# The order of VectorE's and ScalarE's work on a down block in a feed-forward over streamed weights

## The chip, the cores and the metric

One core of a Trainium2 chip runs the whole program. The metric is the device time of one execution in microseconds; of the kernel before it is 1022.06 us, the median of 3 runs (1020.22 to 1024.7). All times of the trace are those of one of these executions, taken by the hardware profiler.

## The reference

The program computes two layers of a first block (attention of three kinds and a gated feed-forward) and then a second block on 256 tokens of width 1024, in float32. The change touches only the feed-forward at the end of the second block:

```python
u = rms_norm(h, norm_mlp_pre[l])
hid = jnp.square(jax.nn.relu(jnp.einsum("btd,df->btf", u, w_up[l])))   # 1024 -> 4096
m = jnp.einsum("btf,fd->btd", hid, w_down[l])                          # 4096 -> 1024
h = h + rms_norm(m, norm_mlp_post[l])
```

## The kernel before

All weights come from HBM as a stream of tiles of 128 x 2048 floats (1 MB each), in the order in which they are used, into `raw`, a ring of four buffers. Float32 products are made of a high and a low part: ScalarE copies a tile to its high half (a rounded type), VectorE subtracts that from `raw` for the low half, and TensorE multiplies high by high, high by low and low by high. A tile's buffer is free again when both halves are made.

The last stage works in 16 passes, j = 0 to 15. Pass j needs the up block j (256 columns of `w_up`) and the down block j (256 rows of `w_down`); the stream holds up block j+1 ahead of down block j, so the buffer of down block j is that of down block j-2. The down product is made by seven quarter products instead of eight (Strassen's scheme with few additions), which need sums of weights and sums of tokens. For a down block j the steps are:

- SyncE (`load`, then L3153) loads the block into `raw` when the high and the low half of block j-2 are made, and one quarter of it also into `sums`, when `shared_low` of block j-2 is made.
- GpSimd (`weight_blocks`, L3019) waits for the landed block and issues a DMA that adds a quarter of the weights onto `raw` (L3025, "the accumulation" below), and then one that adds onto `sums` (L3027).
- VectorE (`weight_sums`, L2892 and L2894) makes two more sums out of `raw`, once the accumulation has landed.
- ScalarE (`quarters_high`, L1997) makes the high half, once the accumulation has landed, and `sums_high` (L2003) that of the sums.
- VectorE (`split(downs[j])`, L2060) makes the low half, and `sums_low` (L2899) the low part of the sums, `shared_low`. `features_low` (L2925, L2928: `gl` and tokens) and `token_blocks` (L2916 to L2920) prepare the other operand.
- TensorE makes the products 1, 2, 3 and 5 of block j in pass j+1 (they need both halves, `gl` and tokens) and 4, 6 and 7 in pass j+2 (they need `shared_low`). Between them stand the two halves of the up product, which ScalarE evicts (`evict`, L1982) and squares (L1991).

The names of tiles show what a row belongs to: `odd_high` and `odd_low` are the halves of the down blocks with odd j, `whi` and `wlo` those of the even ones and of the up blocks. The order of the work is written out by hand: each engine has a program of its own, in which `q.wait_ge` waits for a semaphore of another engine, and an engine runs its instructions strictly in the order of that program. A DMA is issued by the engine in whose program it stands and lands later.

Of the kernel before, what the change touches and what calls it, by code (L numbers as in the profile page):

```python
# [149 lines left out]
def program(nc, wst, prm, msk, prm2, gains, lvl, xt, x, out):  # L150
    ctx = ExitStack()
    with ctx:
# [224 lines left out]
        def landing(sems, j):  # L377
            return sems[j % 2], 16 * (j // 2 + 1)
# [9 lines left out]
        def landed(m):  # L388
            return s_raw[m % RAW], 16 * (m // RAW + 1)
# [15 lines left out]
        def in_halves(m):  # L405
            return plan[m][1] == 0 and plan[m][2:5] == ("in", 2, 1)
# [8 lines left out]
        def is_last(m):  # L415
            return plan[m][1] < 2 and plan[m][2] == "in" and plan[m][3] == 5

        def stacked(m):

            return whi[:, split_slot(m), 0:1024].rearrange("p (k i c) -> p k i c", k=8, i=2)  # L420

        ups = [tile_at[2, "up", j, 0] for j in range(16)]
        downs = [tile_at[2, "down", j, 0] for j in range(16)]
# [3 lines left out]
        def split_slot(m):  # L427

            if m in ups:
                return nth[ups[ups.index(m) % 2]] % SPL  # L430
            if m == downs[15]:
                return split_slot(ups[14])
            if m in downs:
                return ODD_SLOT if downs.index(m) % 2 else nth[last_out] % SPL
            return nth[m] % SPL

        def slot_before(m):

            if m in ups[2:]:
                return ups[ups.index(m) - 2]  # L440
            if m == downs[15]:
                return ups[14]
            if m in downs:
                return downs[downs.index(m) - 2] if downs.index(m) > 1 else last_out
            return order[nth[m] - SPL] if nth[m] >= SPL else None
# [1025 lines left out]
        def scalar_program(e):  # L1471
            q = SQ

            def split(m):

                if m is None:
                    return
                w = plan[m][5]
                q.wait_ge(*landed(m))
                if slot_before(m) is not None:  # L1480
                    q.wait_ge(*used[slot_before(m)])
                if is_last(m):
                    e.activation(stacked(m)[:, :, 0, :], raw[:, m % RAW, 0:w].rearrange("p (k c) -> p k c", k=8),
                                 ACT.Copy).then_inc(*hi(m))
                elif in_halves(m):
                    for c, done in ((0, hi("half", m)), (CH // 2, hi(m))):
                        s = slice(c, c + CH // 2)
                        e.activation(whi[:, split_slot(m), s], raw[:, m % RAW, s], ACT.Copy).then_inc(*done)
                else:
                    e.activation(parts(m)[0][:, 0:w], raw[:, m % RAW, 0:w], ACT.Copy).then_inc(*hi(m))  # L1490
# [291 lines left out]
            def second_block():  # L1782
# [202 lines left out]
                def square_up(j):  # L1985
                    both = E[:, 2 * (j % 2):2 * (j % 2) + 2, 0:L]
                    q.wait_ge(*ff_low[2, j, 1])
                    if j > 1:
                        q.wait_ge(*gl_done[downs[j - 2]])
                        q.wait_ge(*tokens_sum[j - 2])  # L1990
                    e.activation((cc, th)[j % 2][:, :, :], both, ACT.Square).then_inc(*squared_u(j))  # L1991
# [23 lines left out]
                for j in range(16):  # L2015
                    evict(j, 0)
                    if j:
                        features_high(j - 1)
                    if j == 15:
                        quarters_high(15)  # L2020
                    if j:
                        sums_high(j - 1)
                    evict(j, 1)
                    if j:
                        square_up(j)
                    if 0 < j < 15:
                        quarters_high(j)
                    if j < 14:
                        split(ups[j + 2])
                features_high(15)  # L2030
                sums_high(15)
                q.wait_ge(*product[1])
# [14 lines left out]
        def vector_program(e):  # L2047
            q = VQ

            def split(m):  # L2050

                if m is None or on_pool(m):
                    return
                w = plan[m][5]
                q.wait_ge(*hi[m])
                if slot_before(m) is not None:
                    q.wait_ge(*used[slot_before(m)])
                s = slice(CH // 2 if low_shared(m) else 0, w)
                high, low = parts(m)
                e.tensor_tensor(low[:, s], raw[:, m % RAW, s], high[:, s].bitcast(F32), ALU.subtract).then_inc(*lo_v(m))  # L2060
# [497 lines left out]
            def second_block():  # L2558
# [327 lines left out]
                def weight_sums(j):  # L2886
                    r, o = raw[:, downs[j] % RAW, :], sums_at[j % 2]
                    q.wait_ge(*landed(downs[j]))
                    q.wait_ge(*landing(s_t1, j))
                    if j > 1:  # L2890
                        q.wait_ge(*sums_lo[j - 2])
                    e.tensor_tensor(o[:, 512:1024], r[:, 1536:2048], r[:, 1024:1536], ALU.add).then_inc(*dve())  # L2892
                    q.wait_ge(*q.prev)
                    e.tensor_tensor(o[:, 0:512], o[:, 512:1024], r[:, 512:1024], ALU.add).then_inc(*summed_w(j))  # L2894
# [27 lines left out]
                def features_low(j):  # L2922
                    m = downs[j]
                    q.wait_ge(*gh_done[m])
                    e.tensor_tensor(gl[:, j % 2, :, :], (cc, th)[j % 2][:, :, :], gh[:, j % 2, :, :].bitcast(F32),  # L2925
                                    ALU.subtract).then_inc(*gl_done(m))
                    q.wait_ge(*tokens_hi[j])
                    e.tensor_tensor(tokens_low[j % 2], token_sums, tokens_high[j % 2].bitcast(F32),  # L2928
                                    ALU.subtract).then_inc(*tokens_lo(j))
                weight_sums(0)  # L2930
                split(downs[0])
                for j in range(16):
                    if j == 1:
                        input_scale()
                    if j > 1:
                        split(downs[j - 1])
                    if 0 < j < 15:
                        split(ups[j + 1])
                    if j:
                        features_low(j - 1)  # L2940
                    if j == 15:
                        weight_sums(15)
                        split(downs[15])
                    if j:
                        sums_low(j - 1)
                    token_blocks(j)
                    if 0 < j < 15:
                        weight_sums(j)
                features_low(15)
                sums_low(15)  # L2950
                one, up, upper, side = E[:, 0, :], sums_at[0][:, 512:1024], sums_at[0][:, 1024:1536], E[:, 1, :]
# [43 lines left out]
        def pool_program(e):  # L2995
            q = GQ

            def split(m):

                if not on_pool(m) and not low_shared(m):  # L3000
                    return
                w = CH // 2 if low_shared(m) else plan[m][5]
                q.wait_ge(*(hi["half", m] if in_halves(m) else hi[m]))
                if slot_before(m) is not None:
                    q.wait_ge(*used[slot_before(m)])
                for c in range(0, w, PIECE):
                    s = slice(c, c + PIECE)
                    if c == CH // 2 and in_halves(m):
                        q.wait_ge(*hi[m])
                    if is_last(m):  # L3010
                        k = slice(c // 64, (c + PIECE) // 64)
                        g = e.tensor_tensor(stacked(m)[:, k, 1, :], raw[:, m % RAW, s].rearrange("p (k c) -> p k c", c=64),
                                            stacked(m)[:, k, 0, :].bitcast(F32), ALU.subtract)
                        continue
                    g = e.tensor_tensor(wlo[:, split_slot(m), s], raw[:, m % RAW, s], whi[:, split_slot(m), s].bitcast(F32),  # L3015
                                        ALU.subtract)
                g.then_inc(*lo_g(m))

            def weight_blocks(j):  # L3019
                m = downs[j]  # L3020
                q.wait_ge(*landed(m))
                if j > 1:
                    q.wait_ge(*hi[downs[j - 2]])
                    q.wait_ge(*sums_hi[j - 2])
                e.dma_start(raw[:, m % RAW, 1024:1536], wst[m, :, 0:512], accum_op=ALU.add).then_inc(landing(s_t1, j)[0], 16)  # L3025
                q.wait_ge(*landing(s_b22, j))
                e.dma_start(sums_at[j % 2][:, 1024:1536], wst[m, :, 1024:1536],  # L3027
                            accum_op=ALU.add).then_inc(landing(s_q3, j)[0], 16)
# [313 lines left out]
```

## Time and profile before

| what | value |
|---|---|
| median of 3 runs | 1022.06 us |
| the profiled execution, its own time | 1024.7 us |
| its span | 1023.4 us |
| mean granted TensorE clock | 0.995 |
| TensorE busy | 1007.6 us |
| VectorE busy | 801.9 us |
| ScalarE busy | 607.5 us |
| GpSimd busy | 264.2 us |
| the last stage, from its first wait of TensorE | 849 us to the end |

The busy times are sums over the whole span. The last stage shows in the last seven of the 40 slices of the page (25.6 us each). There DMA is busier than anywhere but at the start, with 250 to 275 GB/s. PE stands for TensorE's matmuls, PEld for its weight loads, DVE for VectorE, ACT for ScalarE, POOL for GpSimd and SP for SyncE.

### The profile page before, as it was taken

To read this page: it belongs to the slowest core of one execution; us is meant where nothing else is said; L and a number is where in the kernel's file an instruction comes from. 1 tells how busy PE (TensorE), PEld (TensorE's weight loads), DVE (VectorE), ACT (ScalarE), POOL (GpSimd) and SP (SyncE) were. 2 spreads that over 40 slices of the span, in tenths; PEclk is the share of its full clock that TensorE was granted. 3 is DMA by queue.
4 is the path that set the end of the run, shared out by engine and by line. 5 is a ranking of instruction groups with operands and counts; after the bars stand their busy time and mean duration, and the time that the engine had idled before them with its cause. 6 is when DMAs were issued, how large, how long until landed. Compare 5 with 4: busy or idle time off the path is not lost.

```text
span 1023.4 us, 15419 instructions
## 1 busy us (share of the span) xinstructions
PE 1007.6 (98%) x5880; PEld 856.2 (84%) x5880; DVE 801.9 (78%) x1279; ACT 607.5 (59%) x928; POOL 264.2 (26%) x358
## 2 busy tenths in 40 slices
PE   9999999999999999999999999999999998999996
PEld 6877888888888877788888888998888888998885
DVE  6997569788778887578787778878765569989888
ACT  6575566545556475656555456845544566767664
POOL 0572600000000272700000005029947721112112
PEclk9999999999999999999999999999999999999998
DMA  9641545545555351365554654544445577999981
GB/s 359 230 161 58 178 152 206 197 176 204 206 175 184 102 209 42 139 231 177 200 206 170 203 192 144 197 166 144 147 162 205 205 210 250 265 271 275 263 226 52
DMA packets 34810, 192.88 MB, mean 188 GB/s; under 512 B 3888, under 2 KB 4016, under 8 KB 14384
## 3 DMA queue, kind: packets, MB, share of 16 engines
q1 hardware_dynamic: 30128, 183.50, 50.6%
q0 software_dynamic: 4608, 8.39, 5.1%
q8 instruction: 47, 0.77, 0.3%
q14 instruction: 27, 0.22, 0.1%
HBM read 190.82 MB, written 1.05 MB: 187 GB/s over the span
## 4 chain that ended last, share of the span: by engine, by line
PE 88%; DMA 5%; DVE 3%; ACT 2%; issue 1%; POOL 0%; SPq 0%; ACTq 0%; DVEq 0%
PE pb L808 12%; PE pb L670 9%; PE pb L671 9%; PE pb L673 8%; PE pb L813 7%; DMA raw<-wst 5%; PE pb L887 4%; PE pb L888 4%; PE pb L886 4%; PE pb L815 2%; PE pb L1132 2%; PE pb L1085 2%; PE pb L826 2%; PE pb L827 2%; PE pb L830 2%; PE pb L734 1%
## 5 line engine op out<-in xcount | busy, mean ns | idle before, releaser
L2060 DVE TENSOR_TENSOR wlo<-raw,whi 128x2048 fp32r<-128x2048 f32 (+1 forms) x118 | 266.4, 2263 | 74.6 <-ACT whi L1490 74.5
L1490 ACT ACTIVATE whi<-raw 128x2048 fp32r<-128x2048 f32 x143 | 267.9, 1877 | 43.6 <-PE pb L673 34.5
L3015 POOL TENSOR_TENSOR wlo<-raw,whi 128x256 fp32r<-128x256 f32 x268 | 207.1, 809 | 318.8 <-ACT whi L1490 315.2
L670 PE MATMUL pb<-whi,hb 128*128 128x512 f32 x336 | 134.2, 399 | 0.0
L808 PE MATMUL pb<-hb,whi 128*128 128x512 f32 x560 | 133.7, 389 | 0.0
L671 PE MATMUL pb<-wlo,hb 128*128 128x512 f32 x336 | 130.9, 390 | 0.0
L673 PE MATMUL pb<-whi,hb 128*128 128x512 f32 x320 | 124.9, 390 | 0.0
L808 PEld LDWEIGHTS pb<-hb,whi 128*128 128x128 f32 x560 | 105.1, 188 | 22.2
L813 PEld LDWEIGHTS pb<-hb,wlo 128*128 128x128 f32 x640 | 82.1, 191 | 3.1
L813 PE MATMUL pb<-hb,wlo 128*128 128x256 f32 x640 | 83.0, 283 | 0.0
L670 PEld LDWEIGHTS pb<-whi,hb 128*128 128x128 f32 x336 | 63.1, 188 | 14.5 <-issue 2.2
L671 PEld LDWEIGHTS pb<-wlo,hb 128*128 128x128 f32 x336 | 63.2, 188 | 12.1
L673 PEld LDWEIGHTS pb<-whi,hb 128*128 128x128 f32 x320 | 60.1, 188 | 12.8
L3043 POOL TENSOR_TENSOR sm<-sm 128x1 f32<-128x1 f32 x12 | 6.9, 585 | 244.5 <-DVE sm L2067 243.7
L887 PE MATMUL pb<-wlo,gh 128*128 128x512 f32 x160 | 62.4, 390 | 0.0
L888 PE MATMUL pb<-whi,gl 128*128 128x512 f32 x160 | 62.3, 390 | 0.0
L886 PE MATMUL pb<-whi,gh 128*128 128x512 f32 x160 | 62.2, 389 | 0.0
L826 PE MATMUL pb<-hb,whi 128*128 128x256 f32 x240 | 59.3, 285 | 0.7 <-ACT E L1982 0.7
L1654 ACT ACTIVATE gh<-th 128x512 fp32r<-128x512 f32 x22 | 13.9, 632 | 76.4 <-DVE th L2445 76.4
L827 PE MATMUL pb<-hb,whi 128*128 128x256 f32 x240 | 59.1, 284 | 0.0
L826 PEld LDWEIGHTS pb<-hb,whi 128*128 128x128 f32 x240 | 46.2, 192 | 3.0 <-ACT E L1982 1.9
L827 PEld LDWEIGHTS pb<-hb,whi 128*128 128x128 f32 x240 | 46.2, 193 | 1.1
(497 smaller groups left out, 2105.5 us busy)
## 6 DMA issues: line engine op xcount, KB each, us to landing
raw<-wst SPq DMA_DIRECT2D x159, 1024.0 KB, 4.8
raw<-wst SPq DMA_DIRECT2D x10, 512.0 KB, 4.4
sums<-wst SPq DMA_DIRECT2D x16, 256.0 KB, 5.2
raw<-wst POOLq DMA_DIRECT2D x16, 256.0 KB, 6.5
sums<-wst POOLq DMA_DIRECT2D x16, 256.0 KB, 8.3
gb<-gains SPq DMA_DIRECT2D x3, 512.0 KB, 5.7
XN<-xt SPq DMA_DIRECT2D x2, 512.0 KB, 5.3
X<-x SPq DMA_DIRECT2D x1, 1024.0 KB, 12.6
```

What stands on the lines that cost most here:

```text
L670: e.matmul(o, high[:, s], wh[:, k, :], start=first and k == 0, stop=False)
L671: mm = e.matmul(o, high[:, s], wl[:, k, :], start=False, stop=False)
L673: mm = e.matmul(o, low[:, s], wh[:, k, :], start=False, stop=last and k == 3)
L808: e.matmul(b[:, :], wh[:, k, s], hb2[:, k, :, :].rearrange("p i q -> p (i q)"), start=k == 0, stop=False)
L813: e.matmul(b[:, 0:L], wl[:, k, s], hh[:, k, :], start=False, stop=False)
L826: e.matmul(b, wh[:, k, s], hh[:, k, :], start=k == 0, stop=False)
L827: e.matmul(b, wh[:, k, s], hl[:, k, :], start=False, stop=False)
L887: e.matmul(o, ah, wl[:, k, c], start=False, stop=False)
L888: mm = e.matmul(o, al, wh[:, k, c], start=False, stop=last and k == 1)
L1490: e.activation(parts(m)[0][:, 0:w], raw[:, m % RAW, 0:w], ACT.Copy).then_inc(*hi(m))
L2060: e.tensor_tensor(low[:, s], raw[:, m % RAW, s], high[:, s].bitcast(F32), ALU.subtract).then_inc(*lo_v(m))
L3015: g = e.tensor_tensor(wlo[:, split_slot(m), s], raw[:, m % RAW, s], whi[:, split_slot(m), s].bitcast(F32), ALU.subtract)
```

## The change

The change has three parts. On ScalarE, pass j makes the high half of up block j+2 before that of down block j instead of after it. On VectorE, pass j starts with the low half of up block j+1, goes on with the weight sums of block j (which stood at the end of the pass), and only then makes the low half of down block j-1 (which stood first). On GpSimd, the accumulation of block j no longer waits for the high half of block j-2 and for the high part of its sums.

```diff
@@ scalar_program, the loop over j
                     evict(j, 1)
                     if j:
                         square_up(j)
+                    if j < 14:
+                        split(ups[j + 2])
                     if 0 < j < 15:
                         quarters_high(j)
-                    if j < 14:
-                        split(ups[j + 2])
@@ vector_program, the loop over j
                 for j in range(16):
                     if j == 1:
                         input_scale()
-                    if j > 1:
-                        split(downs[j - 1])
                     if 0 < j < 15:
                         split(ups[j + 1])
                     if j:
+                        weight_sums(j)
+                    if j > 1:
+                        split(downs[j - 1])
+                    if j:
                         features_low(j - 1)
                     if j == 15:
-                        weight_sums(15)
                         split(downs[15])
                     if j:
                         sums_low(j - 1)
                     token_blocks(j)
-                    if 0 < j < 15:
-                        weight_sums(j)
@@ pool_program
             def weight_blocks(j):
                 m = downs[j]
                 q.wait_ge(*landed(m))
-                if j > 1:
-                    q.wait_ge(*hi[downs[j - 2]])
-                    q.wait_ge(*sums_hi[j - 2])
```

On VectorE, before the change, from the token sums of a pass with even j (`cc`) to the start of pass j+1 (L2892 and L2894 are the weight sums, into `sums_50` for even blocks and `sums_51` for odd ones; `s_t10` and `s_t11` are the semaphores of the accumulation, `s_raw3` and `s_raw1` those of the landed block; of the two `wlo` the first is the low half of down block j, the second that of up block j+2):

```order
L2916 TENSOR_TENSOR token_sums<-cc 128x256 [waits tokens_lo,squared_u]
L2918 TENSOR_TENSOR token_sums<-token_sums,cc 128x128 [waits dve]
L2920 TENSOR_TENSOR token_sums<-token_sums,cc 128x128 [waits dve]
L2892 TENSOR_TENSOR sums_50<-raw 128x512 [waits sums_lo,s_t10,s_raw3]
L2894 TENSOR_TENSOR sums_50<-sums_50,raw 128x512 [waits dve]
L2060 TENSOR_TENSOR wlo<-raw,whi 128x2048 [waits used,hi] x2
L2925 TENSOR_TENSOR gl<-cc,gh 128x512 [waits gh_done]
```

The same place with the change:

```order
L2916 TENSOR_TENSOR token_sums<-cc 128x256 [waits tokens_lo,squared_u]
L2918 TENSOR_TENSOR token_sums<-token_sums,cc 128x128 [waits dve]
L2920 TENSOR_TENSOR token_sums<-token_sums,cc 128x128 [waits dve]
L2060 TENSOR_TENSOR wlo<-raw,whi 128x2048 [waits used,hi]
L2892 TENSOR_TENSOR sums_51<-raw 128x512 [waits sums_lo,s_t11,s_raw1]
L2894 TENSOR_TENSOR sums_51<-sums_51,raw 128x512 [waits dve]
L2060 TENSOR_TENSOR wlo<-raw,whi 128x2048 [waits hi]
L2925 TENSOR_TENSOR gl<-cc,gh 128x512 [waits gh_done]
```

Between the token sums of pass j and `gl` of pass j+1 stood the weight sums of block j and then its own low half. Now the low half of up block j+2 comes first, and the weight sums of block j+1 stand ahead of the low half of block j (the second `wlo`).

On SyncE the loads themselves do not move. Three of its rows make a pass (a quarter into `sums`, an up block, a down block), and with the change they read:

```order
L3149 DMA sums_51<-wst 128x512 [waits sums_lo]
L3113 DMA raw<-wst 128x2048
L3113 DMA raw<-wst 128x2048 [waits lo_v,hi]
L3149 DMA sums_50<-wst 128x512 [waits sums_lo]
L3113 DMA raw<-wst 128x2048
```

The second load of each pair is that of the down block j+1; its wait `lo_v` is for the low half of down block j-1, as before. The up block's own wait for a low half is gone, since VectorE now makes that low half first and an earlier wait has covered it.

## Rows read from the trace of the kernel before

**Rows 1.** The page, part 1: TensorE's busy time, share of the span, instructions.
```profile
PE 1007.6 (98%) x5880; PEld 856.2 (84%) x5880; DVE 801.9 (78%) x1279; ACT 607.5 (59%) x928; POOL 264.2 (26%) x358
```

**Rows 2.** Waits, 780 to 1024 us: total us, times, longest us.
```profile
POOL raw L3025 <- DMA raw<-wst: 82.1, 10, 13.0
...
ACT odd_high L1997 <- DMA raw<-wst: 9.3, 4, 3.0
...
DVE sums L2892 <- DMA raw<-wst: 5.0, 3, 1.9
...
POOL raw L3025 <- ACT shared_high L2003: 3.6, 1, 3.6
PE pb L862 <- DVE gl L2925: 3.2, 1, 3.2
...
PEld pb L826 <- ACT E L1982: 1.9, 3, 0.9
...
PE pb L826 <- ACT E L1982: 0.7, 2, 0.5
```

**Rows 3.** Busy time by stretch: first window, length, engines, PEclk, DMA share, GB/s.
```profile
849.30:859.80 10.50, 7.53 (x38) 6.70 (x39) 10.40 (x12) 6.28 (x7) 1.73 (x2) 0.84 0.68 214
880.93:891.50 10.57, 10.57 (x71) 9.71 (x70) 9.69 (x12) 7.56 (x9) 1.74 (x2) 1.00 0.88 251
```

**Rows 4.** Timeline of VectorE from 899 us: start us, us, instruction, idle before.
```profile
899.76 2.28 DVE L2060 TENSOR_TENSOR odd_low<-raw,odd_high 128x2048 fp32r<-128x2048 f32 x1
...
921.04 0.69 DVE L2892 TENSOR_TENSOR sums<-raw 128x512 f32<-128x512 f32 x1 [1.40 <-DMA raw<-wst]
...
922.99 2.29 DVE L2060 TENSOR_TENSOR odd_low<-raw,odd_high 128x2048 fp32r<-128x2048 f32 x1 [0.53 <-ACT odd_high L1997]
```

**Rows 5.** Timeline of SyncE at 902 us: the load of block 7.
```profile
902.12 0.33 SPq L3117 DMA_DIRECT2D raw<-wst  x1
```

**Rows 6.** GpSimd's timeline at 910 us; landing of the load of rows 5.
```profile
910.74 0.87 POOL L3025 DMA_DIRECT2D raw<-wst  x1 [6.39 <-DMA raw<-wst]
...
DMA to landing us min/median/max: 8.3/8.3/8.3
```

**Rows 7.** DMAs into raw: SyncE 600-800 us, SyncE 870-990, GpSimd's accumulations 850-1000.
```profile
DMA to landing us min/median/max: 3.2/4.8/5.1
...
DMA to landing us min/median/max: 5.6/8.0/9.0
...
DMA to landing us min/median/max: 3.7/6.5/10.2
```

**Rows 8.** The accumulations issued at 878.26 and at 888.88 us, likewise.
```profile
DMA to landing us min/median/max: 4.8/4.8/4.8
...
DMA to landing us min/median/max: 6.6/6.6/6.6
```

**Rows 9.** VectorE's timeline at the stage's start and end.
```profile
849.23 2.29 DVE L2060 TENSOR_TENSOR wlo<-raw,whi 128x2048 fp32r<-128x2048 f32 x1
851.45 0.68 DVE L2925 TENSOR_TENSOR gl<-cc,gh 128x512 fp32r<-128x512 f32 x1
...
855.30 0.68 DVE L2892 TENSOR_TENSOR sums<-raw 128x512 f32<-128x512 f32 x1
...
856.63 2.29 DVE L2060 TENSOR_TENSOR odd_low<-raw,odd_high 128x2048 fp32r<-128x2048 f32 x1
...
988.09 2.29 DVE L2060 TENSOR_TENSOR odd_low<-raw,odd_high 128x2048 fp32r<-128x2048 f32 x1 [0.54 <-ACT odd_high L1997]
...
1009.74 1.76 DVE L2899 TENSOR_TENSOR odd_low<-sums,odd_high 128x1536 fp32r<-128x1536 f32 x1 [0.68 <-ACT odd_high L2003]
```

**Rows 10.** TensorE's timeline behind its 3.2 us gap.
```profile
852.81 0.40 PE L864 MATMUL pb<-whi,gl 128*128 128x512 f32 x1
...
854.16 0.63 PE L863 MATMUL pb<-wlo,tokens_high 128*128 128x512 f32 x1
854.59 0.63 PE L864 MATMUL pb<-whi,tokens_low 128*128 128x512 f32 x1
```

## The prediction

> **What bounds the kernel now.** I read the page first. TensorE is busy 98% of the span [rows 1], so almost anything done elsewhere is hidden. All edits lie in the last stage, the feed-forward of the second block, passes j = 0 to 15, so next I read the waits of that stage [rows 2]. TensorE loses 3.2 us once, waiting for VectorE (`gl`, L2925), and 0.7 + 1.9 us waiting for ScalarE's eviction (`E`, L1982). The other engines wait much more, without cost so far: GpSimd 82.1 us in 10 places for down blocks to land. A pass without a wait holds 10.57 us of TensorE [rows 3]; DMA is 88% busy in it.
>
> Third, the timeline of VectorE and of the two engines that issue DMAs, for what a down block goes through. The `raw` buffer of block j is that of block j-2, so SyncE sends the load when the low half of block j-2 is made: `odd_low` of block 5 runs from 899.76 for 2.28, SyncE loads block 7 at 902.12 [rows 4, 5]. GpSimd sends its accumulation into `raw` (L3025) at 910.74, when the block has landed [rows 6], and VectorE's sums of weights (L2892) start at 921.04, having waited 1.40 for that. The low half of block 7 is 922.99 + 2.29 = 925.28 [rows 4]. From low half to low half of block j+2 that is 23.2 us, for two passes that hold 2 x 10.57 = 21.1 us of TensorE. So there is a loop over DMA behind TensorE. It takes two passes a round and is just about as long as they are. That is the number that decides this change.
>
> **The change part by part.** It adds and removes no work: every instruction and DMA is still there; three things move and two waits go.
>
> *Waits of GpSimd (L3023, L3024).* A landed block j already implies the high half of j-2. In 10 places the accumulation waited for the DMA by its label; one wait was for ScalarE, the last (3.6 us, for `shared_high`, block 15) [rows 2], and VectorE comes to block 15 after all the work of pass 14. 0 us.
>
> *ScalarE: up block before down block.* Each is one instruction of 1.9 us; the up block's high half is ready so much earlier, the down block's so much later. ScalarE waited 9.3 us in 4 passes for the accumulation, and this made its evictions late; at most 0.7 + 1.9 = 2.6 us of TensorE's time would come back [rows 2]. The next eviction still stands behind that wait, so I take 0; once TensorE stands still in each pass anyway, ScalarE's order is covered by that.
>
> *VectorE: the sums of block j move ahead of the low half of block j-1.* Before, pass j ended with the sums of block j, and the low half of j-1 stood at the pass's head; the low half of j needed the sums of j only a pass later. Now the order in pass j is: low half of up block j+1, sums of j (which wait for the landed block and its accumulation), low half of j-1. Behind the waiting sums stand the low half of j-1 (TensorE needs it, and SyncE, to load block j+1), then `gl`, tokens, `shared_low`, token sums. So the load of block j+1 waits for the low half of j-1, which now waits for the accumulation of block j, whose own load waited for the low half of j-2. The loop of two passes has become a loop of one pass. One round, each term from a row:
> - low half done to load issued: 902.12 - (899.76 + 2.28) = 0.08 us [rows 4, 5]
> - load of 1 MB to landing: 4.8 us. That is the median in the stretch 600 to 800 us, where loads run mostly alone; in this stage it is 8.0, because up and down loads and accumulations overlap [rows 7]. Now the down load leaves when nothing else is in flight: the up load of the pass left 11 us before. Ends: 4.8 and 8.0.
> - landing to accumulation issued: 910.74 - (902.12 + 8.3) = 0.3 us [rows 5, 6].
> - accumulation to landing: 3.7 at least, 10.2 at most, median 6.5 [rows 7]. It meets one 1 MB up load and a 256 KB load, issued some 2 us before it (both follow `shared_low`, some 3 us behind the low half, and the accumulation is issued 5.2 behind it). Four accumulations met the up load in nearly this way, the shortest 4.8, the longest 6.6 [rows 8]; I take their middle, 5.6.
> - 0.08 us to the sums, their 1.33 (855.30 to 856.63), the low half 2.29 [rows 9]: 3.7 us.
>
> Together 0.08 + 4.8 + 0.3 + 5.6 + 3.7 = 14.5 us a round, against 10.57. TensorE is not in the round: it needs 10.57 and will stand still 3.9 us in each pass, before the products of block j-1.
>
> One rule of the Trainium skill speaks against this change ("DMA: Bandwidth & Descriptors", Rules for kernel authors): issue a DMA early, compute, and wait on its semaphore late. Rows 4 agree: with the wait put late it cost VectorE 1.40 us of a 10.3 us transfer.
>
> *The sum.* Start: pass 1 now has the sums of block 1 (1.33 us) behind the low half that begins at 849.23, and pass 2 has low half of up block 3 and sums of block 2 ahead of the low half of block 1: 849.23 + 2.22 + 1.33 + 3.85 (`gl` with tokens, `shared_low` and token sums, 851.45 to 855.30) + 2.22 + 1.33 + 2.29 = 862.47, against 856.63 + 2.29 = 858.92 before [rows 9]. The load of block 3 hangs on it. From block 1 to block 13 there are 12 rounds: 862.47 + 12 x 14.5 = 1036.47, against 988.09 + 2.29 = 990.38 before [rows 9]. Tail: from there to the last `odd_low` of the sums were 1009.74 + 1.76 - 990.38 = 21.1 us. Now the low half of up block 15 and its wait lie before that point; VectorE has left 3.85 (pass 14), 1.33 + 2.2 + 3.85 + 2.2 = 9.6 (pass 15, with the low halves of blocks 14 and 15), and then the last `gl`, tokens and sums, each behind ScalarE, about 5: some 18.6, so 2.5 less [rows 9]. Change: 1036.47 - 990.38 - 2.5 = +43.6 us. The profiled execution took 1024.7 (span 1023.4) and would take 1068.3; it is 2.6 above the median of 1022.06, so against that I predict 1065.7. In general: time = 891.7 + 12 x round; the break-even is a round of 10.9 us.
>
> **The rivals.**
> - *The transfers stay as slow as they are now.* 8.0 and 6.5 [rows 7] make a round of 18.7 and 1116 us. For it: the accumulation still meets a 1 MB load. Against: the same bytes are spread over a third more time. Chance 0.08.
> - *The transfers get as short as the rows have them.* 4.8 and 3.7: a round of 12.6, 1043 us. For it: the traffic is thinner than before. Against: here it meets the up load. The Trainium skill goes further down ("DMA: Bandwidth & Descriptors", Anatomy of one DMA): 2.0 us and the bytes at 436 GB/s, an estimate of 4.4 and 2.6 us, a round of 11.1 and 1025 us; the 4.8 and 3.7 of rows 7 are already above it. Chance 0.08.
> - *TensorE's clock takes over.* After the 3.2 us gap [rows 2] matmuls of 512 columns take 0.63 us each instead of 0.40 and come 0.43 us apart [rows 10], the 1.2 GHz level for 2.4, and the granted clock of that stretch is 0.84 [rows 3]. Gaps of 3.9 us in each pass will bring this back: (1 - 0.84) x 10.5 = 1.7 us of work more in a pass, 12.3 us, still under 14.5. Only if the clock stayed at the low level all pass long (21 matmuls of 512 columns at 0.43, 48 of 256 at 0.21, about 19 us) would TensorE be the bound: a round of 19 and 1120 us. Chance 0.03.
> - *Not slower.* If blocks landed so far ahead that the moved sums never waited, the ScalarE waits would go and 2.6 us with them: 1019.5. The point that decides: load plus accumulation under 10.57 - 4.1 = 6.5 us (the rest of the round is 4.1). The least that rows 7 allow is 4.8 + 3.7 = 8.5. Chance 0.03, which is also for my having misread who waits for whom.
>
> **How the numbers follow.** My case, a round of 12.9 to 16.5 us, has 0.78; ends of the rivals take the rest. The accumulation between 4.0 and 7.7 us moves the time from 1046 to 1090, and that is the range. No change that a measurement can tell is within 0.5% (5 us): faster 0.01, within 0.02, slower 0.97.
>
> **What would show it.** VectorE's sums (L2892) waiting for a DMA in each of passes 3 to 14, some 5 us each, 60 us in all; TensorE's products of blocks waiting for `gl` or the low half in as many places, 3 to 4 us each; passes of 14.5 us instead of 10.6 between the evictions (L1982); DMA share down to about 0.88 x 10.57 / 14.5 = 0.64; PEclk below 9 in the last slices; everything before 849 us as it was. The prediction is wrong if the round is under 10.9 us, or if TensorE's waits do not line up with the accumulation's landing.

## The result, and the profile after

The changed kernel takes 1069.8 us (median of 4 runs, 1067.5 to 1071.7); the kernel before took 1022.0 beside it (4 runs, 1020.2 to 1024.7). The ratio is 1.0465, with a 95% interval of 1.0433 to 1.0496: slower by 4.7%. The forecast was 1065.7, in a range of 1046 to 1090. In spans of the profiled executions it is 1069.8 against 1023.4, so +46.4 us where +43.6 was forecast.

The page of the changed kernel: busy times (to be read against rows 1), then the granted clock and the DMA share in 40 slices of 26.7 us.

```profile
PE 1023.1 (96%) x5878; PEld 867.8 (81%) x5880; DVE 800.9 (75%) x1279; ACT 607.7 (57%) x928; POOL 264.2 (25%) x358
...
PEclk9999999999999999999999999999999989898988
DMA  9641445555545422646555544534456667777651
```

VectorE, ScalarE and GpSimd have the work they had. TensorE is 15.5 us busier with the same matmuls. That is its clock: in a kernel of the experiments in which the clock was held up (granted clock 0.996) the busy time was 1041.4 us, 34.1 of it on added matmuls, which leaves 1007.3, the 1007.6 of before. The PEclk row shows where the clock was low: in every other slice of the last stage. The DMA row no longer reaches 8 or 9 there.

Waits from 780 to 1070 us: total us, times, longest us. They answer to rows 2.

```profile
POOL raw L3021 <- DMA raw<-wst: 153.5, 14, 13.3
ACT E L1982 <- PE pb L830: 84.9, 28, 9.5
DVE sums L2892 <- issue: 50.3, 11, 5.9
PE pb L862 <- DVE gl L2925: 29.3, 12, 4.5
...
PEld pb L862 <- issue: 13.7, 7, 4.7
```

The weight sums (L2892) waited 5.0 us in 3 places before. Now they wait 50.3 us in 11, and once more 4.2, so 54.5 in 12. The profile puts 11 of these down to "issue", that is, to nothing that it saw. This must not be read as VectorE being slow to issue. The timeline gives the releaser. Here is one round of it, on the engines VectorE, SyncE (SPq) and GpSimd, with the low half of block 1 ahead of it and those of blocks 3 and 13 around it (start us, us, instruction, idle before):

```profile
859.99 2.28 DVE L2060 TENSOR_TENSOR odd_low<-raw,odd_high 128x2048 fp32r<-128x2048 f32 x1
...
891.46 2.29 DVE L2060 TENSOR_TENSOR odd_low<-raw,odd_high 128x2048 fp32r<-128x2048 f32 x1
...
919.86 2.29 DVE L2060 TENSOR_TENSOR odd_low<-raw,odd_high 128x2048 fp32r<-128x2048 f32 x1
...
922.22 0.33 SPq L3113 DMA_DIRECT2D raw<-wst  x1
925.04 0.33 SPq L3149 DMA_DIRECT2D sums<-wst  x1
925.41 11.38 SPq L3113 DMA_DIRECT2D raw<-wst  x2
...
927.37 0.87 POOL L3021 DMA_DIRECT2D raw<-wst  x1 [12.02 <-DMA raw<-wst]
...
932.77 0.69 DVE L2892 TENSOR_TENSOR sums<-raw 128x512 f32<-128x512 f32 x1 [4.57 <-issue]
...
934.11 2.28 DVE L2060 TENSOR_TENSOR wlo<-raw,whi 128x2048 fp32r<-128x2048 f32 x1
...
1034.27 2.28 DVE L2060 TENSOR_TENSOR odd_low<-raw,odd_high 128x2048 fp32r<-128x2048 f32 x1
```

And the landings of DMAs into `raw`: the load issued at 922.22, the up load of 925.41, the accumulation of 927.37, and the accumulations of 867.43 and 1032.00, which are used further down.

```profile
DMA to landing us min/median/max: 4.9/4.9/4.9
...
DMA to landing us min/median/max: 6.2/6.2/6.2
...
DMA to landing us min/median/max: 5.3/5.3/5.3
...
DMA to landing us min/median/max: 8.6/8.6/8.6
...
DMA to landing us min/median/max: 3.7/3.7/3.7
```

The low half of block 5 ends at 919.86 + 2.29 = 922.15. SyncE sends the next down load 0.07 later; it lands after 4.9; 0.3 later GpSimd sends the accumulation, which lands at 927.37 + 5.3 = 932.7; the sums start at 932.77, and the next low half ends at 934.11 + 2.28 = 936.39. (The row of SyncE at 925.41 holds two DMAs in one, the up load and the next down load, which left at 936.47.) From 922.15 to 936.39 are 14.24 us, a closed ring, and TensorE is not in it. The low halves of odd blocks show that every round is of this kind: from block 3 to block 13 there are (1034.27 - 891.46) / 10 = 14.28 us each. The first two take (891.46 - 859.99) / 2 = 15.7 each, of which more below.

The stretches of rows 3, now (window, length, PE, PEld, DVE, ACT, POOL busy, PEclk, DMA share, GB/s):

```profile
907.00:922.00 15.00, 12.37 (x69) 10.93 (x69) 10.36 (x11) 6.81 (x8) 1.75 (x2) 0.89 0.66 192
922.00:937.00 15.00, 12.38 (x69) 10.88 (x69) 10.33 (x13) 8.29 (x10) 1.74 (x2) 0.89 0.66 193
...
1037.00:1044.00 7.00, 6.70 (x23) 5.57 (x24) 6.83 (x9) 0.00 (x0) 0.88 (x1) 0.56 0.11 39
```

A DMA share of 0.66 stands where rows 3 had 0.88 (0.64 was forecast). No engine and no queue is full in this stage any more: the profile of a kernel that is bound by a latency ring.

### The profile page after: what moved, and what is told of

It is laid out like the page before. It is cut to its first block, busy times and chain, and to the rows that moved or that the text cites. A ratio compares the mean times of both kernels' runs of the same rounds, so it can differ in the third digit from the quotient of the medians.

```text
span 1069.8 us, 15366 instructions
## 1 busy us (share of the span) xinstructions
PE 1023.1 (96%) x5878; PEld 867.8 (81%) x5880; DVE 800.9 (75%) x1279; ACT 607.7 (57%) x928; POOL 264.2 (25%) x358
## 4 chain that ended last, share of the span: by engine, by line
PE 82%; DVE 6%; issue 5%; DMA 5%; ACT 2%; POOL 0%; SPq 0%; DVEq 0%
PE pb L808 12%; PE pb L670 9%; PE pb L671 8%; PE pb L673 8%; PE pb L813 7%; DMA raw<-wst 5%; PE pb L887 3%; PE pb L888 3%; PE pb L886 3%; PE pb L815 2%; PE pb L1132 2%; PE pb L1085 2%; PE pb L734 1%; PE pb L733 1%; PE pb L735 1%
## 5 line engine op out<-in xcount | busy, mean ns | idle before, releaser
L808 PEld LDWEIGHTS pb<-hb,whi 128*128 128x128 f32 x560 | 105.1, 188 | 22.2
L670 PEld LDWEIGHTS pb<-whi,hb 128*128 128x128 f32 x336 | 63.1, 188 | 14.5 <-issue 2.2
L1982 ACT ACTIVATE E<-pb 128x256 f32<-128x256 f32 (+1 forms) x32 | 12.6, 400 | 84.9 <-PE pb L830 84.9
L1654 ACT ACTIVATE gh<-th 128x512 fp32r<-128x512 f32 x22 | 13.9, 632 | 76.3 <-DVE th L2445 76.3
L3021 POOL DMA_DIRECT2D raw<-wst x16 | 14.8, 926 | 153.5 <-DMA raw<-wst 153.5
## 6 DMA issues: line engine op xcount, KB each, us to landing
X<-x SPq DMA_DIRECT2D x1, 1024.0 KB, 12.3
```

What stands on the lines that cost most here:

```text
L670: e.matmul(o, high[:, s], wh[:, k, :], start=first and k == 0, stop=False)
L808: e.matmul(b[:, :], wh[:, k, s], hb2[:, k, :, :].rearrange("p i q -> p (i q)"), start=k == 0, stop=False)
```

## The experiments

Eleven kernels were run. The kernel before ran beside each; its medians there were 1021.8 to 1022.7 us.

### Sums back to the end of the pass

Of the changed kernel, with the sums of weights and GpSimd's two waits as they were before. Only ScalarE's new order and "up half first" stay.

```diff
-                    if j:
-                        weight_sums(j)
                     if j > 1:
                         split(downs[j - 1])
...
                     token_blocks(j)
+                    if 0 < j < 15:
+                        weight_sums(j)
...
                 q.wait_ge(*landed(m))
+                if j > 1:
+                    q.wait_ge(*hi[downs[j - 2]])
+                    q.wait_ge(*sums_hi[j - 2])
```

> The changed kernel with the weight sums back at the end of the pass (and with that GpSimd's two waits back); VectorE still makes the low half of the up block before that of the down block, ScalarE still the high half of the up block first. Theory: the loop takes two passes a round again, 1022 us within 4; VectorE's low half of a down block comes 2.2 us later in a pass, which may show as 1 or 2 us. Rival (the new order of the two halves costs TensorE its products in each pass): 2.2 us in each of 12 passes, 1048 us.

Measured: 1021.1 us (10 runs, 1020.0 to 1023.3), ratio 0.999 (0.9977 to 1.0002). VectorE's timeline, and the landings of the accumulations issued from 870 to 990 us:

```profile
901.13 2.29 DVE L2060 TENSOR_TENSOR odd_low<-raw,odd_high 128x2048 fp32r<-128x2048 f32 x1
...
922.25 2.28 DVE L2060 TENSOR_TENSOR odd_low<-raw,odd_high 128x2048 fp32r<-128x2048 f32 x1
...
943.37 2.28 DVE L2060 TENSOR_TENSOR odd_low<-raw,odd_high 128x2048 fp32r<-128x2048 f32 x1
...
DMA to landing us min/median/max: 4.0/4.8/5.5
```

Two passes take 21.12 us, twice the 10.56 of TensorE's work. The whole loss hangs on the place of the sums. What remains of the change is worth nothing that can be told in the time, but not nothing in the profile: the same accumulations took 4.8 to 10.2 us before (median 6.6, same stretch). There they left 2.0 to 3.8 us behind the up load (918.42 and 921.73, for one), here 4.3 to 4.7 (917.53 and 921.84), and more of the load has landed by then. That this is the reason is argued and not shown.

### Sums ahead, nothing else

Of the kernel before: only the sums of weights move ahead of the low half of the down block. The up block's low half stays behind it.

```diff
+                    if j:
+                        weight_sums(j)
                     if j > 1:
                         split(downs[j - 1])
                     if 0 < j < 15:
                         split(ups[j + 1])
...
-                    if 0 < j < 15:
-                        weight_sums(j)
```

> The kernel before with one part of the change alone: VectorE's weight sums of block j move ahead of the low half of down block j-1; the up block's low half stays behind it, and ScalarE and GpSimd are as before. Theory (a loop of one pass through load, accumulation, sums and low half): the whole loss is here. The round has the same terms as in the changed kernel, where it measured 14.3 us, so 1022 + 46 = 1068 us, within 5, and VectorE's sums wait 4 us or more in passes 3 to 14. Rival (the loss needs ScalarE's order too, since the down block's high half comes 1.9 us later and VectorE waits for it): at least 1.9 x 12 = 23 us less, 1045 or below.

Measured: 1090.5 us (1087.9 to 1093.4), ratio 1.0671 (1.0646 to 1.0697). That is 22 us above the expectation, and 21 above the full change. Its trace: two low halves, one round's DMAs and sums, and that accumulation's landing.

```profile
923.83 2.28 DVE L2060 TENSOR_TENSOR odd_low<-raw,odd_high 128x2048 fp32r<-128x2048 f32 x1
...
942.52 0.33 SPq L3116 DMA_DIRECT2D raw<-wst  x1
947.55 0.33 SPq L3152 DMA_DIRECT2D sums<-wst  x1
947.97 0.38 SPq L3116 DMA_DIRECT2D raw<-wst  x1
...
947.66 0.88 POOL L3024 DMA_DIRECT2D raw<-wst  x1 [11.62 <-DMA raw<-wst]
...
955.35 0.69 DVE L2892 TENSOR_TENSOR sums<-raw 128x512 f32<-128x512 f32 x1 [6.83 <-DMA raw<-wst]
...
956.68 2.28 DVE L2060 TENSOR_TENSOR odd_low<-raw,odd_high 128x2048 fp32r<-128x2048 f32 x1
...
DMA to landing us min/median/max: 7.6/7.6/7.6
```

The ring is the same, with one term larger: (956.68 - 923.83) / 2 = 16.4 us a round, of which the accumulation has 7.6 instead of 5.3. In the changed kernel the up load leaves 1.96 us before the accumulation (925.41, 927.37). Here it leaves 0.31 behind it (947.97, 947.66), and a 256 KB load 0.11 ahead of it: they wait for `shared_low`, which now stands behind the up block's low half as well, one 2.2 us instruction later. From block 1 to block 13 the twelve rounds take 197.8 us here (857.37 + 2.28 to 1055.15 + 2.28) and 174.3 in the changed kernel, 23.5 more; 2.6 of that come back at the start, where the low half of block 1 ends at 859.65 instead of 862.27. So the 21 us are put down to "up half first", by what it does to the meeting of two DMAs. The two kernels differ in ScalarE's order and GpSimd's two waits as well. The waits cost nothing in the ring (below); ScalarE's order alone was not tried there, but in both traces no low half of a down block in these rounds waited for ScalarE's high half. The Trainium skill has the rule for it ("DMA: Bandwidth & Descriptors", Issuing engines are not separate DMA queues): transfers started by SyncE and by GpSimd run on the same 16 DMA engines and interleave. The trace agrees: 7.6 us against 5.3.

### ScalarE's order alone

Of the kernel before: `split(ups[j + 2])` ahead of `quarters_high(j)`.

> The kernel before with ScalarE's new order alone. Theory: no change that can be told, 1019 to 1024 us, since ScalarE still waits for the accumulation ahead of the next eviction. Rival (the down block's high half 1.9 us later makes the loop of two passes longer, 23.2 us against 21.1 already): up to 1.9 us in each of 6 rounds, 1033 us.

Measured: 1022.4 us (10 runs), ratio 1.0003 (0.9993 to 1.0014). Nothing, as forecast.

### GpSimd's two waits back

Of the changed kernel, with the two waits (the last hunk of the first experiment) put back.

> The changed kernel with GpSimd's two waits put back. Theory: nothing, 1070 us within 2, since a landed block follows both. Rival (earlier accumulations get in the way of loads): 5 us or more below 1070.

Measured: 1069.4 us (1068.3 to 1071.2), ratio 1.0466 (1.0445 to 1.0487), where the change had 1.0465. They cost nothing. To take them out of the kernel before by themselves was not tried.

### No accumulation

Of the changed kernel, without GpSimd's accumulating DMA into `raw` and the waits for it. It leaves out the adding of a quarter of each down block's weights.

```diff
                 q.wait_ge(*landed(m))
-                e.dma_start(raw[:, m % RAW, 1024:1536], wst[m, :, 0:512], accum_op=ALU.add).then_inc(landing(s_t1, j)[0], 16)
```

> The changed kernel with its order as it is, but GpSimd's accumulation into raw (L3021) left out, and with it the two waits for it; the quarter of the weights that it adds is missing from the result. Theory (the loop closes through load and accumulation): a round is 0.1 + 4.8 + 0.1 + 3.7 = 8.7 us plus what is slower under traffic, less than TensorE's 10.57, so TensorE is the bound again and the time is 1022 us, within 5; VectorE's sums wait under 1 us. Rival (the new order itself, low halves of down blocks late in the pass, costs TensorE 2 us or more a pass): 1045 us or more.

Measured: 1023.6 us (10 runs, 1023.0 to 1025.0), ratio 1.0013 (1.0004 to 1.0023). The ring without its 5.3 + 0.3 us is 14.3 - 5.6 = 8.7 us, shorter than TensorE's 10.57, and TensorE is the bound again, as VectorE's low halves of two passes show:

```profile
914.78 2.28 DVE L2059 TENSOR_TENSOR wlo<-raw,whi 128x2048 fp32r<-128x2048 f32 x1
...
925.35 2.28 DVE L2059 TENSOR_TENSOR odd_low<-raw,odd_high 128x2048 fp32r<-128x2048 f32 x1
```

They stand one pass of 10.57 us apart. The moved sums alone do no harm that is worth more than 1 or 2 us; the moved sums and a transfer in two steps do.

### One more sum, in the ring and out of it

Two kernels that add the same VectorE instruction to the passes of the changed kernel: the first half of the sums is made twice (0.72 us). In the one it stands right behind the first, ahead of the low half, for every block; in the other at the end of the pass, behind the token sums, for blocks 2 to 14. The edit of the first:

```diff
                     q.wait_ge(*q.prev)
+                    e.tensor_tensor(o[:, 512:1024], r[:, 1536:2048], r[:, 1024:1536], ALU.add).then_inc(*dve())
+                    q.wait_ge(*q.prev)
                     e.tensor_tensor(o[:, 0:512], o[:, 512:1024], r[:, 512:1024], ALU.add).then_inc(*summed_w(j))
```

> The changed kernel with the first of the two weight sums made twice (L2892, the same value again, 0.72 us from start to start), so between the accumulation's landing and the low half of the down block. Theory: it lies in each of 12 rounds and in the start and the tail: 12 to 15 times 0.72 = 9 to 11 us, 1070 + 10 = 1080 us, within 2. Rival (TensorE at its lower clock or the DMA rate sets the pass): 1070 us.

> The changed kernel with the same extra sum, but at the end of the pass, behind the token sums, for blocks 2 to 14. Theory: VectorE waits 4.3 us there for the accumulation anyway, so nothing: 1070 us within 2. Rival (VectorE's own work bounds the pass): 1079 us, as with the sum in the round.

Measured: 1080.6 us in the ring (ratio 1.0567, 1.0542 to 1.0591) and 1069.4 at the pass's end (1.0463, 1.0445 to 1.0482). The same work costs 11 us in one place and nothing in the other. In the ring, the low half of block 13 begins at 1045.40 instead of 1034.27, 11.1 us later: 8.1 over the ten rounds from block 3 on (15.09 each for 14.28, of which the added sum is 0.72), the other 3.0 in the passes up to it, where the sums are on VectorE's path already. Its low half of block 3, to be read against 891.46:

```profile
894.50 2.28 DVE L2060 TENSOR_TENSOR odd_low<-raw,odd_high 128x2048 fp32r<-128x2048 f32 x1
```

Where the added sum costs nothing it is taken out of VectorE's wait, as the sums' line in that kernel's waits shows:

```profile
DVE sums L2892 <- issue: 41.9, 11, 4.8
```

This was 50.3 in 11 places without it; 11 x 0.7 is 7.7 of the 8.4 that are gone.

### The clock held up, through pass 15 and through pass 14

Of the changed kernel: three matmul calls of 128x512 on zeros (six matmuls in the trace), behind the narrow product that ends TensorE's work ahead of its wait, in passes 3 to 15, then in passes 3 to 14.

```diff
                     free[up_bank(j, 1)] = ff_low[2, j, 1]
+                    if 2 < j < 15:
+                        keep_warm(0, 512, 512, 512)
                     quarter_products(j - 1, 1, 2, 3, 5)
```

> The changed kernel with three matmuls of 128x512 on zeros (into bank 0, which is free then) behind the second half of the up product in passes 3 to 15, where TensorE waits 3.7 us. Theory: TensorE's clock is not in the rounds, so these stay at 14.2 us; only the tail, where the products of block 13 ran at the low clock (0.43 us apart) and made VectorE wait 2.9 us for gl, gets shorter: 1067 us, within 2.5. Rival (the clock costs 1.7 us in each pass): 20 us less, 1050. If the matmuls do not keep the clock up, or reach beyond the wait, 1070 or up to 5 more.

Measured, through pass 15: 1072.1 us (1071.2 to 1072.9), ratio 1.049 (1.047 to 1.0509): 5 us more than expected. The clock did what was expected (mean granted clock 0.995 of the span instead of 0.978), and the tail got as short as expected; but the added matmuls, 2.84 us in pass 15, stood ahead of the last products, and VectorE's last sums waited 2.45 us for these. So the edit reached beyond TensorE's waits, and the second kernel leaves pass 15 out:

> The changed kernel with the three matmuls on zeros in passes 3 to 14 only, not in pass 15, where TensorE has no wait and they took some 3.3 us of the run before. The theory (the low clock after the last gap made the tail 2.8 us longer than forecast) expects the rounds at 14.2 to 14.4 us, VectorE's wait for gl in the tail gone, and TensorE's end after the last round 2.5 us earlier: 1067.5 us, within 2. If the tail is not set by the clock: 1070 us or above.

Measured: 1068.2 us (4 runs, 1066.5 to 1068.3), ratio 1.044 (1.0426 to 1.0454), clock 0.996, span 1066.9 instead of 1069.8. The medians differ by 1.6 us, and this interval and that of the change overlap. Its trace in pass 14 and at the end:

```profile
1034.41 2.84 PE L628 MATMUL pb<-PT 128*128 128x512 f32 x6 [0.47 <-ACT E L1984]
1037.03 0.47 PE L862 MATMUL pb<-odd_high,gh 128*128 128x512 f32 x1
...
1034.00 2.28 DVE L2062 TENSOR_TENSOR odd_low<-raw,odd_high 128x2048 fp32r<-128x2048 f32 x1
...
1043.86 0.69 DVE L2927 TENSOR_TENSOR gl<-cc,gh 128x512 fp32r<-128x512 f32 x1 [0.19 <-ACT gh L2011]
...
1053.21 1.76 DVE L2901 TENSOR_TENSOR odd_low<-sums,odd_high 128x1536 fp32r<-128x1536 f32 x1 [0.69 <-ACT odd_high L2005]
```

From the low half of block 13 (1034.00 + 2.28) to the last `odd_low` (1053.21 + 1.76) are 18.7 us, against 21.4 in the changed kernel. The kernel with the clock held up through pass 15 has the same tail, 18.7 us. Where the clock was not held up the tail varied: with GpSimd's waits back, otherwise the changed kernel, it took 20.2 us, at a granted clock of 0.76 where the changed kernel had 0.56. The rounds from the second on stayed at 14.4 us on the mean (13.9 to 15.6). So the low clock costs 1.5 to 2.7 us in the tail and nothing in the later rounds, though it makes TensorE's matmuls of the stage 15 us longer in sum. The span is 2.9 us shorter, but the medians do not tell the two kernels apart.

### The first gap, closed in the old order and in the first experiment's

Of the kernel before: in pass 1 VectorE makes the features of block 0 (`gl` and tokens) ahead of the up block's low half, since TensorE's 3.2 us wait of rows 2 is for them.

```diff
                     if j == 1:
+                        features_low(0)
                         input_scale()
...
-                    if j:
+                    if j > 1:
                         features_low(j - 1)
```

> The kernel before, none of the change in it, with VectorE's gl and tokens of block 0 in pass 1 ahead of the low half of up block 2, where TensorE waited 3.2 us for gl. Theory: gl is ready 2.2 us earlier, TensorE's gap shrinks to 1 us, and its 1.7 us at the low clock behind it go: 3 to 4 us faster, 1018.5 us. Rival (the loop of two passes over DMA behind it takes the gain back by waits for evictions): 1021 to 1022 us.

Measured: 1020.4 us (11 runs, 1019.4 to 1021.7), ratio 0.9976 (0.9967 to 0.9986). A gain, of 2.3 us where 3 to 4 were expected. TensorE's wait is down from 3.20 to 0.62 us:

```profile
848.21 0.68 DVE L2925 TENSOR_TENSOR gl<-cc,gh 128x512 fp32r<-128x512 f32 x1
...
849.04 0.47 PE L862 MATMUL pb<-whi,gh 128*128 128x512 f32 x1 [0.62 <-DVE gl L2925]
```

The same edit on top of the first experiment:

> The kernel with the weight sums back at the end of the pass but ScalarE's new order and the up block's low half first (which ran at 1021.1 us), and gl and tokens of block 0 ahead of the low half of up block 2. Theory: the loop of two passes has slack in this order (every pass took 10.56 us), so the whole gain at the start stays: 3.5 to 4 us faster than that, 1017.3 us, within 1.5, and at or under the kernel before with the same edit. Rival: no gain over 1021.

Measured: 1019.7 us (10 runs, 1019.3 to 1022.6), ratio 0.9976 (0.9967 to 0.9986). Expected were 1017.3, within 1.5, so this missed: features first gained 1.4 us over the first experiment's 1021.1 and not the 3.5 to 4 expected. Its span is 1018.2, the other's 1018.4. The two edits together give no more than the one; it is the lowest median of all kernels here, 0.24% under the kernel before by the ratio, and the two cannot be told apart. In the one as in the other TensorE's gap at the start shrank by 2.6 us (3.20 to 0.62, 3.18 to 0.64); where the rest of the expected gain went stays open.

## Why the prediction was right, and where its terms missed

Point by point, in the order of its steps.

- *What bounds the kernel, and the ring.* Held. Putting the sums back, with GpSimd's waits that cost nothing, gave all of the time back (1021.1), taking the accumulation out of the ring did (1023.6), and 0.72 us put in the ring came out as 11 us in the time and outside it as nothing.
- *GpSimd's waits 0, ScalarE's order 0.* Held (1.0466 for 1.0465; 1.0003, this one in the old order of the sums). One reading under it was wrong: before the change four of the accumulation's waits bear a label of ScalarE (8.7, 8.4, 8.4 and 3.6 us), and not the last alone.
- *Up half first.* The forecast counted it only as an instruction that moves. Its sum was right because it was made for the changed order, with the up load 2 us ahead of the accumulation. But the expectation of the experiment with the sums alone kept the same round for the other order, and missed by 22 us. It is the second largest part of the change, and by the traces it pays back about 21 us of a loss that would have been 68 (1090.5 - 1022).
- *Start, 862.47.* Measured 859.99 + 2.28 = 862.27.
- *The round, 14.5.* Load 4.8 (4.8 to 5.1 measured), 0.3, sums and low half 3.7 as forecast. The accumulation was set at 5.6, about the middle of the two ends of rows 8 (5.7), and took 4.7 to 5.6 from the second round on, 5.3 in the median, but for one of 6.7. From the second round on the rounds are 14.26 on the mean, so 11 x 0.24 = 2.6 us less than forecast.
- *All rounds alike.* This missed: the first took 17.5 us, 3.0 more than forecast. Its accumulation took 8.6 us.
- *Tail, 18.6.* This missed: it took (1056.15 + 1.76) - (1034.27 + 2.28) = 21.4, 2.8 more.

Together -0.2 + 3.0 - 2.6 + 2.8 = +3.0 us; the last `odd_low` ended 2.8 us later than forecast (1057.91 for 1055.07), the rest being rounding, and the change of the span is +46.4 for +43.6.

Both misses go back to one step of the prediction: the rival on TensorE's clock priced the low clock in the round alone, found 12.3 under 14.5, and left it out of the sum. At both ends of the stage TensorE's results are in the path. That the sum came out so near is in part luck: the two misses add 5.8 us, and the shorter rounds took 2.6 of them away. The rows of both ends, from the changed kernel's timeline:

```profile
853.43 0.77 PE L862 MATMUL pb<-whi,gh 128*128 128x512 f32 x1 [4.52 <-DVE gl L2925]
854.00 0.63 PE L863 MATMUL pb<-wlo,gh 128*128 128x512 f32 x1
...
865.47 1.76 DVE L2899 TENSOR_TENSOR shared_low<-sums,shared_high 128x1536 fp32r<-128x1536 f32 x1 [1.44 <-ACT shared_high L2003]
...
867.26 0.33 SPq L3149 DMA_DIRECT2D sums<-wst  x1
867.64 0.43 SPq L3113 DMA_DIRECT2D raw<-wst  x1
...
867.43 0.87 POOL L3021 DMA_DIRECT2D raw<-wst  x1 [7.16 <-DMA raw<-wst]
...
1037.30 0.77 PE L862 MATMUL pb<-odd_high,gh 128*128 128x512 f32 x1 [3.76 <-DVE gl L2925]
1037.87 0.63 PE L863 MATMUL pb<-odd_low,gh 128*128 128x512 f32 x1
...
1046.81 0.69 DVE L2925 TENSOR_TENSOR gl<-cc,gh 128x512 fp32r<-128x512 f32 x1 [2.87 <-ACT gh L2009]
...
1056.15 1.76 DVE L2899 TENSOR_TENSOR odd_low<-sums,odd_high 128x1536 fp32r<-128x1536 f32 x1 [0.69 <-ACT odd_high L2003]
```

At the end: TensorE has stood still for 3.76 us, and its matmuls of 512 columns take 0.63 us instead of 0.39, the lower of the two clock levels; the window from 1037 to 1044 has a granted clock of 0.56. ScalarE's eviction and `gh` come late, and VectorE waits 2.87 us for them. That this is the cause is shown: with the clock held up the wait was 0.19 us and the tail 18.7, in two kernels.

At the start: after a gap of 4.52 us the matmuls are slow as well, `shared_high` comes late, and `shared_low` waits for it, once 1.44 us. It starts 3.2 us behind the low half's end (865.47 - 862.27); in the round at 922 it starts 1.1 behind. So the 256 KB and the 1 MB load that follow it leave at 867.26 and 867.64, around the accumulation's 867.43 and not 2 us ahead, as in the experiment with the sums alone. There such a meeting made 7.6 us of 5.3; here it is 8.6. The landing and the meeting are measured. That the slow clock is behind them is not shown by an edit, since no run held the clock up in pass 2, but other traces bear it out. Three kernels of the experiments have the order of the changed one up to here, and one (features first) has the old order and no long gap. From the first matmul behind the gap to ScalarE's next eviction TensorE makes 37 matmuls in each:

| kernel | gap, us | the 37 matmuls, us | granted clock in them | `shared_low` behind the low half, us | accumulation, us | first round, us |
|---|---|---|---|---|---|---|
| changed | 4.52 | 8.37 | 0.68 | 3.2 | 8.6 | 17.5 |
| clock held up through 15 | 4.50 | 8.18 | 0.70 | 3.0 | 8.0 | 16.9 |
| clock held up through 14 | 4.50 | 7.33 | 0.79 | 2.2 | 7.1 | 16.3 |
| GpSimd's waits back | 4.51 | 7.27 | 0.80 | 2.1 | 6.8 | 15.8 |
| features first | 0.62 | 5.88 | 1.00 | | | |

(The kernels that hold the clock up do so from pass 3 on, behind this stretch.) The gap is the same in the first four, and the first round is the longer the longer the clock stayed low. At the full clock the eviction of the changed kernel would come 8.37 - 5.88 = 2.5 us earlier and `shared_high` end at 865.44 - 2.5 = 862.9, an estimate, before VectorE is free for `shared_low` at 864.03; the up load, which left 2.2 us behind the start of `shared_low`, would then leave 1.2 us ahead of the accumulation instead of 0.2 behind it. One later round, at 992 us, took 15.6 with an accumulation of 6.7 us, though its loads left as in the others; why stays open. (Kernels with the clock held up have such a round too, of 15.6 us.)

*What would show it.* The sums wait in 12 passes, 54.5 us where 60 were forecast, but under another label. TensorE's waits for `gl` are 29.3 us in 12 places, 2.4 each and not the 3 to 4 forecast: its slower matmuls fill part of the time in which it would stand still, and some gaps are put down to "issue" (13.7 in 7). DMA share 0.66 for 0.64. PEclk falls below 9 in every other slice of the stage, not in all.

*The other rivals.* Transfers as slow as before: no, 4.9 and 5.3 us instead of 8.0 and 6.5 (whose round adds up to 18.6 and 1115 us, not 18.7 and 1116). Transfers at their shortest: the load yes, the accumulation no (5.3 for 3.7). Not slower: no.

## What to carry to other kernels

Where an instruction frees a buffer for the next transfer, anything that waits for a transfer and is put ahead of it on the same in-order engine joins the two into a ring; add up one trip around it (issue, landing, second DMA, landing, the engine's own work) and compare it with the bound engine's pass, as 14.3 against 10.57 here, where the engine's busy share showed nothing. Then look at which DMAs leave at the same moment inside that ring: one instruction of 2.2 us that decided this was worth about 21 us here. And price the low clock of a waiting TensorE where its results are in the path, at the first and the last pass, even if the round covers it.

## What the runs showed of the hardware

- An accumulating DMA of 256 KB took 3.7 us with no 1 MB load beside it (issued at 1032.00), 4.7 to 5.6 in ten rounds of eleven when such a load had left 2 us earlier (5.3 in the median), and 7.1 to 8.7 when load and accumulation left within 0.6 us of each other (the changed kernel's first round and eleven rounds of the kernel with the sums alone). In a twelfth round there, at 1048.63, it took 5.1, and the load that left beside it 8.8, so which of the two is held up is not always the same. In the other cases looked at the load suffers less: 6.2 us for the up load of 925.41, 6.3 for that of 947.97, against 4.9 for a load that leaves alone. The Trainium skill ("DMA: Bandwidth & Descriptors", Anatomy of one DMA) gives 2.0 us and the bytes at 436 GB/s for one DMA that GpSimd issues, an estimate of 2.6 us for 256 KB; the measured 3.7 is above it, and the measurement decides. The prediction's 4.4 us for a load of SyncE took that fit over to another issuing path; the load measured 4.9.
- Matmuls on zeros while TensorE would have waited kept its mean granted clock at 0.996 instead of 0.978; behind gaps of 3.8 and 4.5 us the matmuls ran at the lower level (0.63 us). Of two shorter gaps of about the same length, 1.86 us at 937 and 1.72 us at 951, the one was followed by 0.63 and the other by 0.40 us, so the length of the last gap alone did not decide it. Of the 15.5 us by which TensorE's busy time grew, the tail shows 1.5 to 2.7 in the time, and the first round 1.7 (15.8 to 17.5 between the kernels above, the clock 0.80 or 0.68); most of the rest lay inside waits.
- A wait for a transfer can stand in the profile as "issue": 11 of 12 did here. The landing, about 0.1 us ahead of the waiting instruction's start (927.37 + 5.3 and 932.77), tells what it was.
